# Layer 0's experts take latent tiles first and context tiles last, with layer 1's latent norm and raw gates among the latter; layer 1's merge reads the gates back

### What is the reference?

```python
for l in range(DEPTH):
    last = l == DEPTH - 1
    h = modulate(rms_norm(x, norm1_g[l]), sh1, sc1)
    hc = modulate(rms_norm(xc, norm1_g[l]), csh1, csc1)
    z = h @ w_in[l]
    zc = hc @ (w_in[l][:, :CTX_KV_COLS] if last else w_in[l])
    ya, yb, yc = ...                       # pooling, neighbourhood and window attention, each @ w_branch
    g = jax.nn.sigmoid(z[..., OFF_G:OFF_G + 3 * D_MODEL]).reshape(*z.shape[:-1], 3, D_MODEL)
    m = g[..., 0, :] * ya + g[..., 1, :] * yb + g[..., 2, :] * yc
    x = x + gt1 * (m @ w_out[l])
    h2 = modulate(rms_norm(x, norm2_g[l]), sh2, sc2)
    x = x + gt2 * peer_ffn(h2, ...)        # per token and head: top 16 of 16384 experts, u.h, gelu, sum of v
    if not last:
        ...                                # the same for the context tokens xc
return rms_norm(x, final_g)
```

### What does the change do?

- Layer 0's experts do all heads of the latent tiles first (iterations 0 to 31), then all heads of the context tiles (32 to 47). The context scores of all heads are kept in `S_ctx`; the latent ones lie in two slots of `modb`.
- Layer 0's query projections: head 1's two, one in each of iterations 0 and 1, then one in every two iterations up to 25.
- Layer 1's latent norm and transposes lie in iterations 32 to 34.
- Layer 1's 24 raw gate pieces on 512 latent tokens are computed in iterations 35 to 46, two in each, 16 matmuls an iteration. Their weights (24 loads of 512 KB) come in and the results (24 stores of 256 KB) go out to `zg_d` in memory in those iterations.
- Layer 1's merge loads 768 KB of branch weights and 768 KB of stored gates for each of 8 column blocks in place of 2304 KB of weights; ScalarE takes the sigmoid straight from the loaded gates, and TensorE does the 4 branch matmuls of each piece alone.
- Layer 1's context tiles are normed on VectorE before and transposed in the middle of the token projections.

```diff
         def place(l, n):
-            return n // live_tiles(l), n % live_tiles(l)
+            if n < FIRST_CTX:
+                return n // LT, n % LT
+            return (n - FIRST_CTX) // CT, LT + (n - FIRST_CTX) % CT
...
         def query_step(l, n, g):
             h, k = place(l, n)
-            span = 2 if live_tiles(l) == NT else 1
-            side = k // span
-            if h == HEADS - 1 or side > 1:
+            if l < DEPTH - 1 and n >= 2:
+                b = 4 + (n - 2) // 2
+                if b >= 2 * HEADS:
+                    return None, (), False
+                if n % 2 == 0:
+                    return b, ((), (0,), (), (1,), (), (2,), (), (3,))[g], False
+                return b, ((), (4,), (), (5,), (6,), (7,), (), ())[g], g == 7
+            if h == HEADS - 1 or k > 1:
                 return None, (), False
...
+            return 2 * (h + 1) + k, ((0, 1), (2,), (3,), (4,), (5,), (6,), (7,), ())[g], g == 7
+
+        def gate_step(l, n, g):
+            if l == DEPTH - 1 or not GATES_AT <= n < GATES_AT + 3 * KB // 2:
+                return None, ()
+            return 2 * (n - GATES_AT) + g // 4, (2 * (g % 4), 2 * (g % 4) + 1)
...
+            def branch_weights(l, j):          # SyncE
+                w, signal = wgb[j % 2], m_w[j % 2]
+                if l == 0:
+                    sp.dma_start(w, t["wgb"][j]).then_inc(signal, 16)
+                else:
+                    sp.dma_start(w[:, 3 * KB:, :], t["wgb"][KB + j, :, 3 * KB:, :]).then_inc(signal, 16)
+                    sp.dma_start(w[:, 0:12, :].rearrange("p a b -> p (a b)").rearrange("p (b n) -> p b n", n=SEQ),
+                                 t["zg_d"][3 * j:3 * j + 3].rearrange("b p n -> p b n")).then_inc(signal, 16)
...
-                with sp.Fori(0, KB // 2 - 1) as i:
-                    for r in range(2):
-                        sp.wait_ge(m_y, 3 * KB * l + 6 * i + 3 * r + 3)
-                        sp.dma_start(wgb[r], t["wgb"][2 * i + (l * KB + r + 2)]).then_inc(m_w[r], 16)
+                for j in range(2, KB):
+                    sp.wait_ge(m_m, 2 + 3 * KB * l + 3 * (j - 1))
+                    branch_weights(l, j)
...
+                    gate_load(0)
+                    gate_load(1)
+                    sp.wait_ge(f_idx, it_base[l] + FIRST_CTX)
+                    shifts_scales(2 * l + 2, (1,))
+                    for c in range(3 * KB):
+                        sp.wait_ge(e_zc, c + 1)
+                        sp.dma_start(t["zg_d"][c], gate_z[:, c % 2, :]).then_inc(e_st[c % 2], 16)
+                        if c + 2 < 3 * KB:
+                            gate_load(c + 2)
...
+            def merge_stored(l):               # TensorE
+                for e in range(3 * KB):
+                    j, b = e // 3, e % 3
+                    if b == 0:
+                        pe.wait_ge(m_w[j % 2], 16 * KB // 2 + 32 * (j // 2 + 1))
+                    pe.wait_ge(m_m, 3 * KB * l + e + 1)
+                    for k in range(PAIRS):
+                        mm = pe.matmul(PS[:, 4 * (e % 2) + 2, 0:SEQ], wgb[j % 2][:, 3 * KB + b * PAIRS + k, :],
+                                       oT[b][:, k, 0:SEQ], start=k == 0, stop=k == PAIRS - 1)
+                    mm.then_inc(m_y, 1)
...
                         if last:                # TensorE, experts, after the matmuls of group g of iteration n
                             scores(b)
+                        if l == 0 and (n, g) in TURN_AT:
+                            turn(2, TURN_AT[n, g], 4, 2)
+                        c, blocks = gate_step(l, n, g)
+                        if blocks:
+                            if blocks[0] == 0:
+                                pe.wait_ge(e_w[c % 2], 16 * (c // 2 + 1))
+                                pe.wait_ge(n_c, c_base[2] + 2 * LT)
+                                if c >= 2:
+                                    pe.wait_ge(e_zc, c - 1)
+                            for kb in blocks:
+                                mm = pe.matmul(PS[:, 6 + c % 2, :], gate_w[:, c % 2, kb, :], hT[:, kb, 0:SEQ],
+                                               start=kb == 0, stop=kb == KB - 1)
+                            if KB - 1 in blocks:
+                                mm.then_inc(e_z, 1)
...
+                    if l and k == LT:           # TensorE, token projections of layer 1
+                        ...
+                        turn(2 * l, LT, 0, 4)
+                        turn(2 * l, LT + 1, 0, 4)
+                        pe.wait_ge(n_c, c_base[2 * l + 1])
```

More of the change, by code:

```diff
@@ L171, in build @@
         xtmp = view(14592, 2, 512)
[L173 to L176, removed]
+        S_lat = modb[:, 2:4, :]
+        S_ctx = view(0, HEADS, CT * 2 * P)
+        at = HEADS * CT * 2 * P
+        UV = view(at, RING, 2 * D)
+        at = at + RING * 2 * D
+        gate_w = view(at, 2, KB, P)
+        gate_z = view(at + 2 * D, 2, SEQ)
         wqs = view(at, 2, 9, P)
@@ L264, in build @@
         s_store = sem("s_store")
+        e_w = [sem("e_w0"), sem("e_w1")]
+        e_st = [sem("e_st0"), sem("e_st1")]
+        e_z, e_zc, n_rest = sem("e_z"), sem("e_zc"), sem("n_rest")
         def before(l, per):
@@ L275, in build @@
         bt_count = lambda l: NT + live_tiles(l)
+        ss_base = [0, 1, 2, 4, 5, 6]
         q_base = [before(l, live_tiles) for l in range(DEPTH + 1)]
@@ L347, in bodies, with scores_of @@
                 body(PAIRS - 1, None, False)
+        FIRST_CTX = HEADS * LT
+        GATES_AT = FIRST_CTX + 3
+        NORM_AT = {(FIRST_CTX + 1, 0): 0, (FIRST_CTX + 1, 2): 1, (FIRST_CTX + 1, 6): 2, (FIRST_CTX + 2, 0): 3}
+        TURN_AT = {(FIRST_CTX + 1, 4): 0, (FIRST_CTX + 1, 6): 1, (FIRST_CTX + 2, 2): 2, (FIRST_CTX + 2, 4): 3}
         def place(l, n):
-            return n // live_tiles(l), n % live_tiles(l)
+            if n < FIRST_CTX:
+                return n // LT, n % LT
+            return (n - FIRST_CTX) // CT, LT + (n - FIRST_CTX) % CT
+        def scores_of(l, n, side):
+            h, k = place(l, n)
+            if k < LT:
+                return S_lat[:, h % 2, (2 * k + side) * P:(2 * k + side + 1) * P]
+            return S_ctx[:, h, (2 * (k - LT) + side) * P:(2 * (k - LT) + side + 1) * P]
         def query_step(l, n, g):
             h, k = place(l, n)
-            span = 2 if live_tiles(l) == NT else 1
-            side = k // span
-            if h == HEADS - 1 or side > 1:
-                return None, (), False
[L360 to L365, removed]
+            if l < DEPTH - 1 and n >= 2:
[6 more added lines that the diff above has]
+            if h == HEADS - 1 or k > 1:
+                return None, (), False
+            return 2 * (h + 1) + k, ((0, 1), (2,), (3,), (4,), (5,), (6,), (7,), ())[g], g == 7
[3 more added lines that the diff above has]
+            return 2 * (n - GATES_AT) + g // 4, (2 * (g % 4), 2 * (g % 4) + 1)
         block = ctx.enter_context(nc.Block())
@@ L395, in _, with rows @@
                 sp.dma_start(dst[:], t[name]).then_inc(s_const, 16)
-            def rows(l, which, parts, signal):
+            def rows(l, which, parts, signal, vs=None):
                 for part in parts:
-                    for v in range(streams(2 * l + which, part)):
+                    for v in range(streams(2 * l + which, part)) if vs is None else vs:
                         dst = gt[:, v, :] if part == 2 else modb[:, 2 * v + part, :]
@@ L403, in rows, with shifts_scales @@
                         sp.dma_start(dst, t["mods_d"][v:v + 1, o:o + D].to_broadcast([P, D])).then_inc(signal, 16)
-            def shifts_scales(i):
-                rows(i // 2, i % 2, (0, 1), n_in[i])
+            def shifts_scales(i, vs=None):
+                rows(i // 2, i % 2, (0, 1), n_rest if vs == (1,) else n_in[i], vs)
             def gate_rows(i):
@@ L458, in _ @@
                     else:
-                        sp.dma_start(wgb[0], t["wgb"][l * KB]).then_inc(m_w[0], 16)
+                        branch_weights(l, 0)
                     sp.dma_start(inv_n, t["inv_n"][g:g + 1, :].to_broadcast([P, TOK])).then_inc(p_inv, 16)
                 sp.wait_ge(p_z, (l + 1) * PAIRS)
-                sp.dma_start(wgb[1], t["wgb"][l * KB + 1]).then_inc(m_w[1], 16)
+                branch_weights(l, 1)
                 sp.wait_ge(p_ya, py_base[l + 1])
@@ L466, in _ @@
                     sp.dma_start(wout_l[i], t["w_out"][l, 0, :, i * DB:(i + 1) * DB, :]).then_inc(s_wo[0], 16)
-                with sp.Fori(0, KB // 2 - 1) as i:
-                    for r in range(2):
-                        sp.wait_ge(m_y, 3 * KB * l + 6 * i + 3 * r + 3)
-                        sp.dma_start(wgb[r], t["wgb"][2 * i + (l * KB + r + 2)]).then_inc(m_w[r], 16)
-                sp.wait_ge(m_y, 3 * KB * (l + 1))
+                for j in range(2, KB):
+                    sp.wait_ge(m_m, 2 + 3 * KB * l + 3 * (j - 1))
+                    branch_weights(l, j)
+                sp.wait_ge(m_m, 2 + 3 * KB * (l + 1))
                 for i in range(2):
```

(138 more changed lines are left out.)

### What did one profiled run look like?

How to read it: one execution, slowest core, us unless ns; L and a number is a source line. 1 busy time by engine, 2 the same in 40 slices (tenths; PEclk the granted TensorE clock), 3 DMA queues, 4 the chain that set the end, 5 groups by cost and what they waited for, 6 DMA issues and landing times.

```text
span 5168.0 us, 40761 instructions
## 1 busy us (share of the span) xinstructions
PE 4333.9 (84%) x12169; PEld 2033.2 (39%) x12169; DVE 3305.1 (64%) x8003; ACT 1220.5 (24%) x3154; POOL 1470.0 (28%) x1365
## 2 busy tenths in 40 slices
PE   7989999878888888888787789789978888888876
PEld 3555555433333333333333235454433333333332
DVE  3256463367777777777787852551157777777786
ACT  1245100022222222222222211440012222222221
POOL 0000011024444444444444420000014444444443
PEclk8999999989999999999999989889989999999999
DMA  4110344269999999999999961112139999999998
GB/s 190 59 40 8 128 164 158 71 277 420 415 418 413 419 410 421 413 421 414 416 419 415 415 267 55 42 47 79 74 143 421 421 419 417 414 415 420 411 420 347
DMA packets 221562, 1516.54 MB, mean 293 GB/s; under 512 B 26026, under 2 KB 26794, under 8 KB 51906
## 3 DMA queue, kind: packets, MB, share of 16 engines
q0 software_dynamic: 195872, 1384.26, 65.3%
q1 hardware_dynamic: 25332, 130.09, 6.8%
q10 hardware_dynamic: 176, 0.08, 0.0%
HBM read 1509.01 MB, written 5.32 MB: 293 GB/s over the span
## 4 chain that ended last, share of the span: by engine, by line
PE 44%; DMA 30%; DVE 18%; ACT 4%; issue 3%; SPq 0%; POOL 0%; DVEq 0%; ACTq 0%; POOLq 0%
DMA arena<-in_peer_uv,expert_u 30%; PE PS L759 15%; PE PS L698 8%; DVE arena L1281 7%; PE PS L703 4%; PE PS L556 4%; PE PS L573 3%; PE PS L717 3%; PE PS L731 2%; PE PS L644 1%; PE PS L634 1%; ACT arena L965 1%; PE PS L598 1%; PE PS L678 1%; ACT arena L960 1%
## 5 line engine op out<-in xcount | busy, mean ns | idle before, releaser
L759 PE MATMUL PS<-arena 128*128 128x512 f32 x5120 | 2421.9, 619 | 631.8 <-ACT arena L965 630.0
L1359 POOL DMA_INDIRECT arena<-in_peer_uv,expert_u x1280 | 1426.9, 1115 | 2793.1 <-PE PS L759 1749.1
L1281 DVE CUSTOM_DVE_ANT_0 arena<-arena,H 128x1024 f32<-128x1024 f32 x1280 | 1545.3, 1224 | 424.4 <-DMA arena<-in_peer_uv,expert_u 411.7
L759 PEld LDWEIGHTS PS<-arena 128*128 128x128 f32 x5120 | 957.1, 195 | 2017.4 <-issue 1147.8
L960 ACT ACTIVATE arena<-arena 128x2 f32<-128x2 f32 x640 | 130.1, 203 | 2125.7 <-DVE arena L1281 2125.5
L965 ACT ACTIVATE arena<-ident,arena 128x128 f32<-128x128 f32 x1280 | 443.9, 394 | 147.7 <-DVE arena L1284 146.8
L731 PE MATMUL PS<-arena 128*128 128x512 f32 (+1 forms) x768 | 312.1, 524 | 1.4 <-ACT arena L808 1.4
L1350 POOL DMA_DIRECT2D modb<-in_ada_t x76 | 40.1, 528 | 802.1 <-DVEq L81 802.1
L1284 DVE TENSOR_TENSOR arena<-arena 128x2 f32<-128x2 f32 x640 | 104.1, 163 | 233.7 <-ACT arena L960 233.7
L731 PEld LDWEIGHTS PS<-arena 128*128 128x128 f32 x768 | 146.5, 191 | 179.1 <-issue 176.1
L698 PE MATMUL PS<-arena,H 128*128 128x512 f32 (+1 forms) x576 | 212.3, 525 | 1.9 <-ACT arena L910 1.9
(11 more groups left out here) (149 smaller groups left out, 3797.0 us busy)
## 6 DMA issues: line engine op xcount, KB each, us to landing
modb<-in_ada_t POOLq DMA_DIRECT2D x80, 512.0 KB, 4.3
arena<-in_peer_uv,expert_u POOLq DMA_INDIRECT x1280, 13.0
H<-in_wgb SPq DMA_DIRECT2D x8, 2304.0 KB, 8.5
arena<-in_wgb SPq DMA_DIRECT2D x8, 2304.0 KB, 8.5
arena<-in_wqs SPq DMA_DIRECT2D x32, 576.0 KB, 8.3
arena<-in_w_tok SPq DMA_DIRECT2D x4, 2048.0 KB, 13.7
arena<-in_wqk SPq DMA_DIRECT2D x8, 1024.0 KB, 4.8
arena<-in_w_out SPq DMA_DIRECT2D x8, 1024.0 KB, 6.7
```

The costliest lines, as they stand in the source:

```text
L759: mm = pe.matmul(PS[:, 2 * e + half, :], diag[:, c % DIAGS, :], UV[:, c % RING, D + half * 512:D + (half + 1) * 512], start=x == 0, stop=x ...
L1281: dve.tensor_tensor_reduce(row, row, H[:, k, :], 1.0, 0.0, ALU.mult, ALU.add, act_in[:, e, s:s + 1]).then_inc(u_dot, 1)
L1359: pool.indirect_dma_start(UV[:, c % RING, :], None, t["peer_uv"][l], bass.IndirectOffsetOnAxis(ap=expert_u[:, n % AHEAD, s:s + 1], axis=0) ...
```

### How fast was the old version?

| What | Value |
|---|---|
| Time, median of 3 runs | 5180.34 us |
| The profiled execution's own time | 5169.83 us |
| Its span in the profile | 5168.0 us |
| Mean granted TensorE clock | 0.957 |
| TensorE matmul busy | 4333.9 us (84%) |
| VectorE busy | 3305.1 us (64%) |
| ScalarE busy | 1220.5 us (24%) |
| Gather queue, share of the 16 DMA engines' span | 65.3%, 1384.26 MB |
| Weight loads and stores, share of the same | 6.8%, 130.09 MB |
| The chain of waits, by engine | TensorE 44%, DMA 30%, VectorE 18% |

### What was expected?

The prediction took TensorE to bound layer 1's merge and the DMA engines layer 0's experts. Its terms, -165 + 5 + 46 + 16 - 5 = -103 us, gave 5077 us, range 5045 to 5125 us.

### Faster or slower?

Faster: a run takes 2.3% less time than it did.

The changed kernel takes 5063.9 us (the median of four runs), against 5179.1 us for the kernel before; the ratio is 0.9767, with a 95% interval of 0.9738 to 0.9796. So it is 2.3 to 2.5% faster, 115 to 130 us. (One disturbed execution of 6410.6 us, at a mean granted clock of 0.651, is left out of the ratio.)

What follows compares the result with a forecast made beforehand.

Steps and rivals of the forecast that it cites:

- Merge: Layer 1's merge, bound by TensorE: without the gates the 24 pieces lose 24 x 6.87 = 165 us.
- Loads that come late in the merge: Layer 1's merge: 5 us left for late loads, with 10.3 us for each column block of three pieces.
- Bytes in the experts: Layer 0's experts, bound by the DMA engines: the gates add 18.9 MB, 46 us at 415 GB/s.
- TensorE's gate work in the experts: Layer 0's experts: 16 matmuls, 13.7 us an iteration, cost some 16 us over 12 iterations.
- Layer 1's start: Ahead of layer 1's first token projection: part of the norm goes, taken as 5 us less.
- The order of the tiles and the denser first projections: Layer 0's experts: denser projections of iterations 0 and 1 disappear in the other terms; no separate charge.
- The rival: Layer 0's experts: in-order gate steps return all 165 us, plus 46 us of transfers, about 5220 us; slower, chance 0.04.

### Why the prediction came out as it did

The main cause of the gain: the 24 raw gate pieces (the gates' matmuls, ahead of the sigmoid) leave layer 1's merge, where TensorE worked back to back and set the pace, and go to layer 0's experts, where the DMA engines are the limit and TensorE had time to spare (349 of 440 us busy before). The merge fell from 250.9 to 85.6 us, 165.3 us, and the experts grew by 46.0 us. With the gates alone put back into the merge the kernel took 5165.3 us, and the changed one 5048 to 5064 us: the gates are worth 101 to 117 us of the 115 to 130 us, the new order of the tiles with the early norm 13.6 us (7 to 18 us by the interval). The forecast of 103 us saved had this mechanism, and two of its terms were charged for losses that did not come, 5 us in the merge and 16 us in the experts.

- Merge, forecast 165 us less. Measured 165.3 us less. The gate had taken 6.87 us of each of the 24 pieces.
- Loads that come late in the merge, forecast 5 us. This step failed: it measured nothing. Each of the two 768 KB loads of a column block landed in 4.3 to 6.1 us (medians) and a column block takes 10.3 us, so no wait for a load stands in the merge.
- Bytes in the experts, forecast 18.9 MB at 415 GB/s, 46 us. With the transfers kept and three quarters of the gate matmuls left out, layer 0's experts took 45.6 us more than with no gates at all, which is 414 GB/s. In the twelve iterations with gate work the DMA engines gave 420 GB/s. The Trainium skill, in "DMA: Bandwidth & Descriptors", section "Where 436 GB/s comes from", puts the ceiling of a core's 16 ports at 435 GB/s and says that transfers between memory and SBUF are bound at about 358 GB/s, a stack's bandwidth divided by its two cores. These 420 GB/s, with a program on one core, lie under the first figure and above the second, and the measurement decides.
- TensorE's gate work in the experts, forecast 16 us on top of the bytes. This step failed too, and is the larger of the two: with three quarters of the gate matmuls left out the experts took only 1.9 us less. An iteration takes the longer of two sums, not both. The DMA sum is 18.4 MB at 420 GB/s, 43.9 us, and TensorE's is 96 MATMUL instructions of 0.43 us, 41.3 us. With the transfers left out and all matmuls kept, the iteration came down to 41.25 us, with TensorE busy for all of it, and with every gate matmul done twice it went up to 54.8 us, TensorE's sum of 55 us. The 16 us were read from the fall of the rate, 420 to 415 GB/s, in iterations with projections; but in the gate iterations the rate stayed at 420 GB/s with more than twice that work on TensorE, so that fall was no measure of what TensorE's work costs the transfers. What caused it no run shows. That the ring of eight slots evens out the steps within an iteration is the likely reason why the two sums overlap so well, and was not tested.
- Layer 1's start, forecast 5 us less. Measured 11.3 us less until the first token projection and 3.6 us more in the projections, so 7.7 us less in all. What is left of the gap, 10.7 us, ends with a wait for the token weights, so more early norm would bring nothing as long as they are loaded only then.
- The order of the tiles and the denser first projections, forecast at nothing. With the gates put back and the new order kept, layer 0's experts took 1897.7 us against 1899.2 us in the kernel before.
- Not in the sum: 14.5 us more ahead of layer 0's experts and 5.6 us more in layer 1's attention and pooling, in code that the change leaves alone. The 14.5 us go with a lower granted clock in layer 0's window attention (0.62 for 0.74 and 0.79), and they went away when the same kernel ran again (first update at 1150.2 us for 1163.7 us), which then took 5048.2 us. The 5.6 us did not go away (6.0 us in the repeat); with the same code there the other runs took 317.4 to 321.5 us for 317.0 us before, and their cause stays open. In the first profile the two together, 20.1 us, made up for most of what the sum had charged too much: the stages that it names came to 127 us less, not 103, from 165.3 less in the merge, 46.0 more in the experts and 7.7 less at layer 1's start. That the forecast of 5077 us came within 13 us of the first time is in part luck; it is 29 us from the second.
- The rival, that all 165 us of gate work come back in the ring's loop on top of the bytes, was wrong for this amount of work, and more work would have made it partly true. With every gate matmul done twice TensorE's sum is 55 us, the iteration took 54.8 us, and the kernel 5185.8 us (one run), all the gain lost. The margin here is 43.9 less 41.3 us, under 3 us an iteration.

### What carries over to other kernels?

Work moved from a stage that one engine fills to a stage that another fills is charged as the longer of the two engines' sums for an iteration, where buffers several steps deep lie between them (eight slots here; no run has fewer); the slack of the engine that takes the work is hidden time, and beyond it every microsecond counted in full here. Add up both sums from rows before moving: the bytes that the moved work brings (weights in, results out) were nearly its whole price here, 46 us for 165 us. Before a difference of 10 to 15 us is put down to a change, look at the stages that it leaves alone, and at their granted clock.

### What did the runs show of the hardware?

- One and the same kernel ran 12.7 us apart (5060.95 and 5048.29 us in its two profiled executions), and was 13.5 us apart already at the first update of layer 0's experts. The difference arose in layer 0's window attention, where TensorE's clock differed. In both, TensorE was busy for 5.8 and 6.0 us of the ten before the stretch in which the granted clock stood at 0.50, its lower level of 1.2 GHz; it came back sooner in one. Ten-microsecond stretches from 360 to 400 us, first in the slower execution and then in the faster one:

```profile
360.00:370.00 10.00, 5.76 (x49) 3.52 (x48) 4.12 (x16) 6.30 (x19) 0.00 (x0) 0.86 0.01 2
370.00:380.00 10.00, 6.11 (x17) 3.58 (x18) 4.80 (x14) 4.08 (x10) 0.00 (x0) 0.50 0.98 350
380.00:390.00 10.00, 10.00 (x36) 5.92 (x35) 5.74 (x19) 4.54 (x13) 0.00 (x0) 0.50 0.14 56
390.00:400.00 10.00, 10.00 (x48) 6.83 (x46) 5.39 (x16) 4.09 (x13) 0.00 (x0) 0.61 0.01 2
```

```profile
360.00:370.00 10.00, 5.99 (x51) 3.57 (x49) 4.30 (x18) 6.19 (x20) 0.00 (x0) 0.87 0.01 2
370.00:380.00 10.00, 5.88 (x17) 3.40 (x18) 4.61 (x13) 4.09 (x11) 0.00 (x0) 0.50 0.95 339
380.00:390.00 10.00, 10.00 (x40) 6.04 (x40) 6.16 (x21) 4.88 (x13) 0.00 (x0) 0.60 0.17 67
390.00:400.00 10.00, 9.53 (x76) 6.46 (x74) 8.78 (x33) 7.40 (x20) 0.00 (x0) 1.00 0.01 2
```

  What decides when it comes back stays open. The slower form stood in four profiles, all of kernels that hold the gates in layer 0's experts, and the faster one in the kernel before, in the one with the gates put back, and in the repeat, which ran on another chip. The repeat shows that the program alone does not decide it; whether the chip has a part in it is not shown.
- The DMA engines gave 420 GB/s over the twelve gate iterations both with TensorE 96% busy (504.3 of 526.9 us) and with it 79% busy (416.2 of 526.1 us): TensorE's work cost the transfers nothing that these runs show.
- A DMA share of 1.00 does not say that the DMA engines are the limit. It read 1.01 at 420 GB/s, where they were, and 1.00 at 408 GB/s, where TensorE was, busy for 440 of 440 us; at 334 GB/s it read 0.92.
